# Evacuation order of the per-layer input, and a per-token norm of the depthwise part

## What was changed

In the per-layer input stage a `w_pp` group is evacuated before the rest of the next weight block is taken, not behind it; its addition of squares comes behind the new x; the last gained rest (`ple_rest(3)`) is taken inside `w_pp3`, and the last addition of squares and the copy of the taps come behind `w_pp3`. In the depthwise part's norm the sums of squares are formed per token (one column for each 128 tokens), root and reciprocal work on 128x2, and the factors are spread over the partitions by two products with a diagonal; ScalarE's table for the root is loaded ahead of the last squares. ScalarE takes the high parts of pairs 1 and 2; VectorE scales and splits in another order. The first group of `pw2` takes high and rest products of one chunk after each other. The idle products are 2 and 5 in place of 8. The lists of step names, left out below, get `convr` (TensorE), `convdiag` (VectorE), and `convh1`, `convh2`, `conv3a` (ScalarE).

```diff
--- before.py
+++ after.py
@@ -87,7 +87,7 @@
 
 
-PLE_REST = [("w_pp1", 0, 0), ("w_pg2", 0, 0), ("w_pg3", 0, 0), ("ffn1_up0", 0, 0)]
+PLE_REST = [("w_pp1", 0, 0), ("w_pg2", 0, 0), ("w_pg3", 0, 0)]
 
@@ -388,7 +388,10 @@
             return conv_last if (i, c) == (3, 1) else misc[:, i, c * T:(c + 1) * T]
 
-        conv_ss = ps[:, by["pw1"].group0 % 2, 0, T:2 * T]
+
+        conv_ss = ps[:, by["pw1"].group0 % 2, 0, T:T + NT]
+        conv_r = ps[:, 1 - by["pw1"].group0 % 2, 0, T:2 * T]
+        conv_diag = gained[:, :, 0:P]
 
...
@@ -616,7 +619,7 @@
                     places = [(kk, c) for kk in range(kn) for c in range(p.width // P)]
                     ends = j == len(p.kns) - 1
-                    rows = p.halves(g) and not (first and ends)
+                    rows = p.halves(g) and not (first and (ends or p.name == "pw2"))
 
@@ -673,10 +676,26 @@
                     if not early and c == 1:
                         pe.wait_ge(squared, q + 4)
-                    last = mm(conv_ss, ones[:, :], acc[:, 0, :] if early else sq[:, (q + 3) % 2, c, :],
-                              start=early, stop=not early and c == 1, skip_group_check=True)
+                    squares = acc[:, 0, :] if early else sq[:, (q + 3) % 2, c, :]
+                    for t in range(NT):
+                        last = mm(conv_ss[:, t:t + 1], squares[:, t * P:(t + 1) * P], ones[:, 0:1], start=early and t == 0,
+                                  stop=not early and c == 1, skip_group_check=True)
                 if not early:
                     last.then_inc(norm_sum, 1)
+
+            def idle_products(n):
+
+                for _ in range(n):
+                    mm(ps[:, by["pw1"].group0 % 2, 1, 0:T], ones[:, :], cos[:, :], start=True, stop=True,
+                       skip_group_check=True)
+
+            def conv_factors():
+
+                dv_did(pe, "convdiag")
+                for t in range(NT):
+                    last = mm(conv_r[:, t * P:(t + 1) * P], ones[:, :], conv_diag[:, t, :], start=True, stop=True,
+                              skip_group_check=True)
+                last.then_inc(s_pe, 1)
 
@@ -973,8 +992,9 @@
                     conv_sum(True)
                     conv_sum(False)
-                    for _ in range(8):
-                        mm(ps[:, by["pw1"].group0 % 2, 1, 0:T], ones[:, :], cos[:, :], start=True, stop=True, skip_group_check=True)
+                    idle_products(2)
+                    conv_factors()
+                    idle_products(5)
                 if p.name == "mla_kr":
@@ -1234,19 +1254,24 @@
                     q = pairs["conv"][0] + 3
                     act.wait_ge(summed, q - 1)
+                    load_table(ACT.Sqrt)
                     pe_did(act, "conv3a")
                     act_fn(sq[:, q % 2, 0, :], conv_out(3, 0), ACT.Square).then_inc(half_squared, 1)
                     pe_did(act, "conv3")
                     act_fn(sq[:, q % 2, 1, :], conv_out(3, 1), ACT.Square).then_inc(squared, 1)
-                    norm_step("conv")
+                    act.wait_ge(norm_sum, norms["conv"] + 1)
+                    act_fn(root_tok[:, :], conv_ss, ACT.Sqrt, bias=consts[:, 0:1], scale=1.0 / D).then_inc(norm_root, 1)
                     for i in range(4):
                         for c in (2 * i, 2 * i + 1):
                             dv_did(act, "convn0a" if c == 0 else f"convn{i}")
                             at = GAIN_AT["conv_norm_2"] + c
                             last = act_fn(plain[:, c, :], plain[:, c, :], ACT.Silu, scale=gain[:, at:at + 1])
-                            if c == 0 or c % 2:
+                            if c % 2 or i in (0, 3):
                                 last.then_inc(s_ac, 1)
                                 settle()
+                        if i in (1, 2):
+                            nc.scalar.copy(parts[:, 16 + 2 * i:18 + 2 * i, 0, :], units(2 * i, 2)).then_inc(s_ac, 1)
+                            settle()
                 if p.name == "mla_kr":
@@ -1462,14 +1487,14 @@
                 if kind == "ple":
                     c = p.evac[1]
-                    if c >= 2:
-                        add_squares("ln_f", c)
                     v.wait_ge(gate_out, by[f"w_pg{c}"].gate0 + 1)
                     xs = x[:, 2 * c:2 * c + 2, :]
                     step(TT(t2[:, :, :], total, units(2 * c, 2), ALU.mult))
                     taken()
                     TT(xs, xs, t2[:, :, :], ALU.add).then_inc(new_x, 1)
                     v.wait_ge(new_x, new_x_at["ln_f"] + c + 1)
+                    if c >= 2:
+                        add_squares("ln_f", c)
 
@@ -1478,8 +1503,6 @@
                         ALU.mult, ALU.subtract).then_inc(ready, 1)
                 halves[0] += 2
-                if c == 3:
-                    add_squares("ln_f", 4)
 
@@ -1726,8 +1749,10 @@
                                 add_squares("ffn1_up0", c)
                         for j in range(len(p.kns)):
-                            if p.name in ("w_pg1", "w_pg2", "w_pg3") and j == 1:
+                            if p.name in ("w_pg1", "w_pg2", "w_pg3") and j == 1 or p.evac[0] == "ple":
                                 evacuate(p, g, None, 0)
+                            if p.name == "w_pp3":
+                                ple_rest(3)
                             ahead(p, g, j, None)
@@ -1748,7 +1773,8 @@
                         if p.name == "w_pg0":
                             split(parts[:, 16:18, :, :], units(66, 2), 2)
-                        if p.name == "w_pg3":
+                        if p.name == "w_pp3":
+                            add_squares("ln_f", 4)
                             pe_did(v, "tapsT")
@@ -1761,7 +1787,7 @@
                             if 1 <= g < 3:
                                 attend(f"mla{g - 1}", 1, "norm", par=g - 1)
-                        if p.name not in ("w_pg1", "w_pg2", "w_pg3"):
+                        if p.name not in ("w_pg1", "w_pg2", "w_pg3") and p.evac[0] != "ple":
                             evacuate(p, g, None, 0)
@@ -1797,24 +1823,49 @@
                                 split(parts[:, 24:28, :, :], units(60, 4), 4)
                 if p.name == "pw1":
-                    norm_step("conv")
-                    for i in range(5):
+                    v.wait_ge(norm_root, norms["conv"] + 1)
+                    vec.reciprocal(rstd_tok[:, :], root_tok[:, :]).then_inc(norm_read, 1)
+                    v.wait_ge(norm_read, norms["conv"] + 1)
+                    for t in range(NT):
+                        ins = TS(conv_diag[:, t, :], ident[:, :], rstd_tok[:, t:t + 1], None, ALU.mult)
+                    done("convdiag", ins)
+                    pe_did(v, "convr")
+                    step(vec.tensor_copy(rstd[:, :], conv_r))
+
+                    def scaled(i):
+
                         if i in (0, 3):
                             for c in range(2):
                                 ins = TT(unit(2 * i + c), conv_out(i, c), rstd[:, :], ALU.mult)
                                 if i == 0 and c == 0:
                                     done("convn0a", ins)
                             done(f"convn{i}", ins)
-                        elif i < 4:
+                        else:
                             done(f"convn{i}", TT(units(2 * i, 2), misc[:, i, :].rearrange("p (k t) -> p k t", k=2),
                                                  bcast(rstd[:, :], 2), ALU.mult))
-                        if i == 1:
-                            for c, name in enumerate(("conv0a", "conv0")):
-                                ac_did(v, name)
-                                split(parts[:, 16 + c:17 + c, :, :], units(c, 1), 1)
-                        elif i:
-                            ac_did(v, f"conv{i - 1}")
-                            split(parts[:, 14 + 2 * i:16 + 2 * i, :, :], units(2 * i - 2, 2), 2)
+
+                    def split_chunk(c, name):
+
+                        ac_did(v, name)
+                        split(parts[:, 16 + c:17 + c, :, :], units(c, 1), 1)
+
+                    def rest_pair(i):
+
+                        ac_did(v, f"convh{i}")
+                        TT(parts[:, 16 + 2 * i:18 + 2 * i, 1, :], units(2 * i, 2),
+                           parts[:, 16 + 2 * i:18 + 2 * i, 0, :].bitcast(F32), ALU.subtract).then_inc(ready, 2)
+                        halves[0] += 2
+
+                    scaled(0)
+                    scaled(1)
+                    split_chunk(0, "conv0a")
+                    split_chunk(1, "conv0")
+                    scaled(2)
+                    rest_pair(1)
+                    scaled(3)
+                    rest_pair(2)
+                    split_chunk(6, "conv3a")
+                    split_chunk(7, "conv3")
                 if p.name == "mla_kr":
```

(6 more changed lines are left out.)

## The computation

```python
def first_block(x, p, ...):
    ...
        h3 = rmsnorm(x, ln3[i])
        x = x + jax.nn.sigmoid(h3 @ w_pg[i]) * (p[i] @ w_pp[i])
    return rmsnorm(x, ln_f)

def conv_module(h, w_pw1, w_dw, g_norm, w_pw2):
    u = h @ w_pw1
    a, b = jnp.split(u, 2, axis=-1)
    u = a * jax.nn.sigmoid(b)
    u = lax.conv_general_dilated(u, w_dw[:, None, :].astype(u.dtype), window_strides=(1,),
        padding=[(CONV_WIDTH - 1, 0)], dimension_numbers=("NWC", "WIO", "NWC"),
        feature_group_count=D_MODEL)
    u = jax.nn.silu(rmsnorm_2(u, g_norm))
    return u @ w_pw2
```

## Baseline

| | before |
|---|---|
| median of 3 runs | 1498.21 us (1497.02 to 1498.53) |
| the profiled execution's own time | 1498.53 us |
| its span | 1496.7 us |
| TensorE busy | 1478.7 us (99%) |
| VectorE busy | 1138.2 us (76%) |
| ScalarE busy | 746.7 us (50%) |
| mean granted TensorE clock | 0.998 |

### Profiler output for the unedited kernel

One profiled execution on the slowest core, in us unless ns is written; L12 is line 12 of the kernel. 1 busy time (PEld: TensorE's weight loads), 2 busy tenths in 40 slices (PEclk: granted clock), 3 DMA queues, 4 the chain that ended last, 5 costly groups with the idle time before them and its releaser, 6 DMA issues.

```text
span 1496.7 us, 25182 instructions
## 1 busy us (share of the span) xinstructions
PE 1478.7 (99%) x9761; PEld 1326.5 (89%) x9761; DVE 1138.2 (76%) x1523; ACT 746.7 (50%) x1013; POOL 51.4 (3%) x97
## 2 busy tenths in 40 slices
PE   9999999999999999999999999999999999999997
PEld 7889899998888988888986888999888998888887
DVE  7877766798865788797876877678776698887754
ACT  5645456444443475454544555345544444555443
POOL 4000000200000000000221000000000000000000
PEclk9999999999999999999999999999999999999999
DMA  8646664566655566656632666567665664466553
GB/s 255 176 127 179 186 182 136 168 184 194 185 188 190 161 188 186 189 155 190 212 114 68 186 184 195 156 191 211 188 191 157 193 171 148 130 187 189 165 173 112
DMA packets 267932, 259.72 MB, mean 174 GB/s; under 512 B 15901, under 2 KB 266091, under 8 KB 267840
## 3 DMA queue, kind: packets, MB, share of 16 engines
q1 hardware_dynamic: 265776, 255.36, 57.3%
q0 software_dynamic: 1760, 2.55, 0.7%
q10 hardware_dynamic: 304, 0.53, 0.1%
HBM read 257.34 MB, written 1.07 MB: 173 GB/s over the span
## 4 chain that ended last, share of the span: by engine, by line
PE 93%; DVE 3%; ACT 1%; issue 1%; DMA 0%; SPq 0%; DVEq 0%; ACTq 0%
PE ps L609 43%; PE ps L615 22%; PE ps L657 22%; PE misc L878 2%; PE misc L691 1%; PE misc L832 1%; DVE wsplit L1295 1%; PE misc L823 1%; DMA raw<-in_w_in_dram 0%; PE misc L853 0%; DVE plain L1368 0%; PE misc L687 0%; ACT wsplit L1017 0%; PE misc L782 0%; PE misc L800 0%
## 5 line engine op out<-in xcount | busy, mean ns | idle before, releaser
L1295 DVE TENSOR_TENSOR wsplit<-raw,wsplit 128x1024 fp32r<-128x1024 f32 (+2 forms) x530 | 583.1, 1130 | 102.0 <-ACT wsplit L1017 91.5
L1017 ACT CAST wsplit<-raw 128x1024 fp32r<-128x1024 f32 (+2 forms) x530 | 493.9, 970 | 176.9 <-DMA raw<-in_ffn_w_dram 89.2
L609 PE MATMUL ps<-xa,wsplit 128*128 128x512 f32 x1552 | 387.9, 392 | 1.7 <-ACT wsplit L1017 1.6
L609 PEld LDWEIGHTS ps<-xa,wsplit 128*128 128x128 f32 x1552 | 284.7, 188 | 58.6 <-issue 3.1
L609 PE MATMUL ps<-parts,wsplit 128*128 128x512 f32 x1068 | 267.4, 393 | 4.4 <-DVE parts L1324 2.8
L609 PEld LDWEIGHTS ps<-parts,wsplit 128*128 128x128 f32 x1068 | 195.4, 189 | 43.0 <-issue 2.0
L1045 ACT COPY lohalf<-ps 128x512 f32<-128x512 f32 x152 | 89.0, 586 | 282.5 <-PE ps L609 237.6
L615 PE MATMUL ps<-xa,wsplit 128*128 128x256 f32 x1552 | 218.3, 283 | 0.0
L1345 DVE TENSOR_TENSOR val<-ps,lohalf 128x512 f32<-128x512 f32 x152 | 105.0, 691 | 142.5 <-ACT lohalf L1045 142.0
L615 PEld LDWEIGHTS ps<-xa,wsplit 128*128 128x128 f32 x1552 | 206.2, 191 | 7.6
L657 PE MATMUL ps<-xa,wsplit 128*128 128x256 f32 x1368 | 170.0, 284 | 0.7 <-DVEq L1340 0.7
(11 more groups left out here) (303 smaller groups left out, 1002.1 us busy)
## 6 DMA issues: line engine op xcount, KB each, us to landing
raw<-in_ffn_w_dram SPq DMA_DIRECT2D x176, 512.0 KB, 3.8
raw<-in_w_in_dram SPq DMA_DIRECT2D x76, 512.0 KB, 3.7
raw<-in_ffn_w_dram SPq DMA_DIRECT2D x96, 384.0 KB, 3.1
raw<-in_w_mlp_dram SPq DMA_DIRECT2D x64, 512.0 KB, 3.6
raw<-in_conv_w_pw_dram SPq DMA_DIRECT2D x24, 512.0 KB, 3.5
raw<-in_ffn_w_dram SPq DMA_DIRECT2D x32, 256.0 KB, 3.1
raw<-in_w_o_gla_dram SPq DMA_DIRECT2D x8, 512.0 KB, 3.7
raw<-in_w_out_dram SPq DMA_DIRECT2D x8, 512.0 KB, 3.5
```

What stands on the lines that cost most here:

```text
L609: return mm(ps[:, bank, c, :], still, both.rearrange("p h t -> p (h t)"), start=p.k0[j] + kk == 0, stop=end, skip_group_check=True)
L1017: nc.scalar.copy(wsplit[:, slot, 0:kn, 0, 0:p.width], raw[:, slot, 0:kn, 1, 0:p.width]).then_inc(hi_done, 1)
L1295: TT(wsplit[:, slot, 0:kn, 1, 0:p.width], raw[:, slot, 0:kn, 1, 0:p.width], wsplit[:, slot, 0:kn, 0, 0:p.width].bitcast(F32), ALU.subtract ...
```

## On the chip

Change in run time: -0.17%.

| | before | after |
|---|---|---|
| median time, 20 runs each | 1498.21 us | 1495.36 us |
| the profiled execution's own time | 1498.53 us | 1495.37 us |
| its span | 1496.7 us | 1493.6 us |
| TensorE busy | 1478.7 us | 1478.4 us |
| mean granted TensorE clock | 0.998 | 0.999 |

The ratio after to before is 0.9983, 95% interval 0.9977 to 0.9989. The medians differ by 2.85 us, the profiled executions by 3.16 us, and the spans by 3.1 us. One disturbed execution of the kernel after is left out of the ratio.

The account below looks back on a forecast made before the run. TensorE was busy 1478.7 of 1496.7 us, so only idle stretches or clock could be won. 1498.2 - 1.5 (per-layer input) - 2.8 (depthwise part) = 1493.9 us, stated as 1494.2 for the clock's uncertainty, range 1492.5 to 1497.0.

Parts of the forecast that it names:

- The per-layer input: Per-layer input stage: TensorE's waits of 0.68 and 1.62 us go, a new one of about 0.85 comes; net 1.5 us.
- the depthwise part: End of the depthwise part: the first pw2 group ends near 811.8 us, not 814.6, a gain of 2.8 us.
- held back for the clock: First pw2 group: part of the clock's gain was uncertain, so 1494.2 us was said for a sum of 1493.9.
- a new one of about 0.85 us: Norm product behind the per-layer input: TensorE there 1.6 us sooner, its sum of squares only about 0.7 us sooner.
- The norm's factors by the route per token: Depthwise norm: short root and reciprocal, diagonals, products and a 0.42 us copy deliver the factors about 0.4 us sooner.
- ScalarE's rounding: Depthwise part: two casts of 0.43 us leave VectorE's chain; pairs one and two arrive 0.9 and 1.1 us sooner.
- The clock: First pw2 group: granted clock of 0.56 and 0.58 for 4 us costs about 1.7 us; steadier feeding keeps it up.
- The share without the clock: End of the depthwise part: only about 1.2 us are won there if the clock still falls.
- the slower way that the forecast named: Next norms: TensorE waits, clock falls; about 2 us more lost than won, 1500 us; slower by over 0.2% given 0.03.

## Review

### Why the prediction held, and where its terms were off

The forecast was 1494.2 us (1492.5 to 1497.0), most likely faster by over 0.2%; 1495.36 us was measured, faster by 2.85 us or 0.19% at the medians. The direction and the range held. The class held to be likeliest (0.64), faster by over 0.2%, did not come: its bound lies at 3.0 us, and the median came out within it. The time was 1.16 us above the forecast. The per-layer input gave 0.1 us less than its term and the depthwise part 0.4 us less, 0.6 us were lost behind the last computation, and 0.3 us lie between the profiled executions and the medians; 0.3 us had been held back for the clock.

**Main cause.** The change is faster because TensorE, the engine that bounds the kernel, is fed without long gaps in two places. The last group's first vector operation came 3.77 us sooner, counted from a mark ahead of both places (3.71 on the timeline); 2.40 us were won at the end of the depthwise part and 1.39 at the per-layer input. The largest single piece in the profiled executions is the granted clock of TensorE in the first `pw2` group, behind the depthwise part. It fell to 0.56 and 0.58 in two windows of 2 us before, and stays at 1.00 after. With nothing but idle products put into the waits of the kernel before, the clock held and the group ended 1.43 us sooner. With the old order of the group's first products (all high ones, then the low ones) put back into the kernel after, it fell again and the group ended 1.57 us later. In these profiled executions the piece is worth 1.4 to 1.6 us. That leaves 0.8 to 1.0 of the 2.40 us to what else the depthwise part won, above all parts that arrive sooner.

**The per-layer input: 1.5 us forecast, 1.39 measured.** The forecast said that both waits (0.68 and 1.62 us) go and that a new one of about 0.85 us comes ahead of the norm product, as the last squares are added behind one weight rest. Both went, and the new wait is 0.51 us. A second new one, 0.34 us ahead of `w_pg3`, was not foreseen: VectorE took a gained rest (527.08 to 527.96 us) before it evacuated `w_pg2`, whose buffer `w_pg3` needs. The sum came out near the truth partly by luck. Its terms were that TensorE reaches the norm product 1.6 us sooner and that the sum of squares is ready about 0.7 us sooner; by these two the product can start only about 0.8 us sooner, as it waits for the sum, and not 1.5. The sum was ready 1.27 us sooner (542.59 for 543.86) and TensorE was there 1.84 us sooner (542.14 for 543.98), so both terms were too small. With this part alone the compute ended 1.30 us sooner.

**The norm's factors by the route per token: 0.4 us sooner forecast, 0.28 measured.** From the first sum of squares to the factors it was 4.09 us before (799.15 to the reciprocal's end at 803.24) and 3.81 after (797.87 to the copy's end at 801.68). The five short steps take 2.04 us together (0.26, 0.17, 0.48, 0.71 and 0.42), and 2.27 us from the root's start to the factors; the root of 0.47 us and the reciprocal of 1.75 us that they replace took 2.26 us from start to end. The steps themselves thus win nothing. The whole gain comes from a root that starts 1.54 us behind the first sum and not 1.83: before, it started as its table load of 1.28 us ended (800.98 us), and in the kernel after that load is out of the way. The route per token is the smallest part of the gain.

**ScalarE's rounding: 0.9 and 1.1 us forecast.** As ScalarE takes the high parts of pairs one and two, these should reach TensorE that much sooner. The splits of pairs one and two end 2.04 and 2.26 us sooner on the timeline (806.15 for 808.19, 807.85 for 810.11), 0.76 and 0.98 us once the 1.28 us brought along are taken off. These hold the 0.28 us of the factors. The waits of 1.65 and 1.12 us shrank to 0.95 and 0.31.

**The clock: about 1.7 us forecast for the cost of the slow stretch, 1.4 to 1.6 measured.** That it would stay up was right, but the forecast put it down to the earlier parts and the mixed order alone, by which TensorE does the high and rest products of a chunk as soon as it arrives. It took the idle products too: without the five of them the clock fell again (0.57 and 0.58), and without the mixed order as well (0.66 and 0.50). With both, TensorE was busy for 3.31 of the 4 us in which the old kernel, ahead of the fall, had been busy for 1.47. The Trainium skill, "TensorE: Matmul & The Clock Gate", Part 1, says that a gate passes half or all of the clock's pulses by how busy the array is. These traces agree, as windows wholly inside a slow stretch read 0.50, which is 1.2 GHz (in the kernel before those of 0.5 us from 808.5 to 811.5), and the others 1.00, which is 2.4 GHz; a value between, like 0.56, is a window in which the level changed.

**The depthwise part in all: 2.8 us forecast, 2.40 measured,** by the 0.1 to 0.3 us of each term above. The share without the clock was put at 1.2 us and came to 0.8 to 1.0. Nothing of it was lost again: the slower way that the forecast named, TensorE waiting at the next norms with a second fall of the clock, did not come (3.68 us sooner at 811 us, 3.71 at 1485 us).

**The step that was missing.** The sum took the compute's gain for the time's. The end of the span moved by 3.1 us only, as 0.6 us were lost behind the last computation: a packet of the instruction queue came among the output stores, and the last store landed in 3.3 us, not 2.7. With 24 tiny ScalarE operations more, more than 1,200 us ahead of the end, the packet left the stretch and the median fell by 0.62 us to 1494.74. The Trainium skill, "Runtime: NRT & Kernel Launch", Instruction fetch mechanics, says that crossing a block of instructions costs one DMA operation that is mostly hidden. These traces agree ahead of the end: the kernel with the 24 operations fetches one packet more (30, not 29), and its last group starts when it did (1485.47 for 1485.45). Behind the last computation the fetch was not hidden, as the 0.6 us show.

**What is left of the difference** between 3.16 us at the profiled executions and 2.85 at the medians is spread. The 20 executions of the kernel before lie in three groups: nine at 1496.8 to 1497.2 us, six at 1498.2 to 1498.6, and five at 1499.4 to 1499.9. In later executions of it the mean clock was 0.998 to 0.999 near 1497, mostly 0.997 to 0.998 near 1498.3, and 0.996 near 1499.6. Its profile shows one of the middle group. Of 19 executions of the kernel after, 17 lie between 1494.95 and 1495.46. The likely reason is that the slow stretch begins at another point of the group in each execution, or does not come; this was only argued, as each kernel left one trace. The kernel before with its waits filled, whose clock held, has its median at 1497.17 us, near the fastest group. By an estimate from these rows that group lost nothing to the clock: 1.39 us of the per-layer input and the 0.8 to 1.0 us of the depthwise part that are not clock, less the 0.6 us at the end, are 1.6 to 1.8 us, and the kernel after lies 1.6 us under 1497.0. So the clock's 1.4 to 1.6 us may be a gain in some executions only, none in the fastest nine of the 20; no trace of such a one shows it.

### What to carry to other kernels

Where the bounding engine is TensorE, look at its granted clock in the microseconds behind every wait, not only at the wait: here waits of 1.65 and 1.12 us were followed by some 1.5 us lost to the clock. In the kernel before, five more idle products in these waits won them back; the kernel after needed its idle products and an order that does all the work of a chunk on arrival, as the clock fell without either. Follow one instruction through both traces from mark to mark, up to the last store: a gain of 3.7 us in compute was one of 3.1 us in time. And when the end moves by half a microsecond against the compute, look at the instruction queue among the last transfers, as a few instructions more or less on an engine shift its fetches.

### What the runs showed of the hardware

- An instruction fetch among the output stores cost 0.6 us. From the last group's first vector operation to the end of the span it was 8.1 to 8.2 us in the four kernels with it, and 7.5 to 7.6 us in the four without. The change took ScalarE from 1013 to 1016 busy instructions, and the fetch came in; 24 more took it out again.
- The clock fell behind waits of TensorE of 1.65 and 1.12 us in the kernel before, and behind waits of only 0.95 and 0.65 us in the kernel after with the old order.
- Kernels whose profiled execution shows the fall scatter over 2.2 to 3.3 us from execution to execution. Of those whose clock held, the kernel after lies within some 0.5 us in 17 of 19 executions, and the one with filled waits in 8 of 10. That the fall makes the scatter was not shown.
